# S5 rotations by half-partition products on VectorE, and another place for layer 0's last input block

**Profile.** One profiled execution on the slowest core, in us unless ns is written; L12 is line 12 of the kernel. 1 busy time (PEld: TensorE's weight loads), 2 busy tenths in 40 slices (PEclk: granted clock), 3 DMA queues, 4 the chain that ended last, 5 costly groups with the idle time before them and its releaser, 6 DMA issues.

```text
span 1478.5 us, 19582 instructions
## 1 busy us (share of the span) xinstructions
PE 1398.3 (95%) x7079; PEld 1185.0 (80%) x7079; DVE 1170.9 (79%) x1040; ACT 951.4 (64%) x839; POOL 153.4 (10%) x194
## 2 busy tenths in 40 slices
PE   7879899998998799999999999999999999999994
PEld 6757899997787688878888888888888887888883
DVE  5785588445575788998888898889898888889884
ACT  5433534344453677877787787787787777778772
POOL 4921428000300100000000000000000000000001
PEclk9979999999989899999999999999999999999997
DMA  7343587784632899999999999999999999999992
GB/s 279 122 109 116 166 252 247 250 262 149 173 122 71 301 380 388 342 385 397 390 345 394 396 333 396 393 339 395 393 347 385 395 385 349 394 387 349 394 377 102
DMA packets 201216, 449.07 MB, mean 304 GB/s; under 512 B 10224, under 2 KB 33232, under 8 KB 201008
## 3 DMA queue, kind: packets, MB, share of 16 engines
q1 hardware_dynamic: 198320, 441.24, 82.3%
q0 software_dynamic: 2848, 7.21, 2.0%
HBM read 427.85 MB, written 19.40 MB: 303 GB/s over the span
## 4 chain that ended last, share of the span: by engine, by line
PE 86%; DVE 4%; POOL 4%; ACT 3%; DMA 2%; issue 1%; SPq 0%; ACTq 0%; POOLq 0%; DVEq 0%
PE psum L1490 27%; PE psum L1492 27%; PE psum L1491 27%; PE psum L1798 2%; DVE wlo L1322 1%; ACT whi L929 1%; DMA par<-in_params 1%; PE psum L1597 1%; PE psum L1596 1%; PE psum L1479 1%; ACT L929 1%; PE psum L1759 0%; DMA ya<-scratch_rows,row 0%; PE psum L1769 0%; POOL zT L583 0%
## 5 line engine op out<-in xcount | busy, mean ns | idle before, releaser
L1322 DVE TENSOR_TENSOR wlo<-ringM,whi 128x2048 fp32r<-128x2048 f32 x240 | 547.6, 2292 | 87.5 <-ACT whi L929 87.5
L929 ACT ACTIVATE whi<-ringM 128x2048 fp32r<-128x2048 f32 x240 | 458.3, 1915 | 91.3 <-PE psum L1492 91.2
L1490 PE MATMUL psum<-whi,xgh 128*128 128x512 f32 x896 | 354.4, 395 | 6.6 <-DVE wlo L1322 6.6
L1492 PE MATMUL psum<-whi,xgl 128*128 128x512 f32 x896 | 349.4, 390 | 0.0
L1491 PE MATMUL psum<-wlo,xgh 128*128 128x512 f32 x896 | 348.7, 389 | 0.0
L1322 DVE TENSOR_TENSOR wlo<-ringA,whi 128x2048 fp32r<-128x2048 f32 x96 | 219.3, 2290 | 16.6 <-ACT whi L929 16.0
L1003 DVE TENSOR_TENSOR llo<-ringA,lhi 128x1024 fp32r<-128x1024 f32 x122 | 146.2, 1240 | 103.5 <-ACT lhi L782 103.1
L782 ACT ACTIVATE lhi<-ringA 128x1024 fp32r<-128x1024 f32 x122 | 122.5, 1054 | 155.0 <-PE psum L1492 147.3
L1490 PEld LDWEIGHTS psum<-whi,xgh 128*128 128x128 f32 x896 | 168.3, 188 | 42.6 <-DVE wlo L1322 9.6
L1492 PEld LDWEIGHTS psum<-whi,xgl 128*128 128x128 f32 x896 | 168.1, 188 | 36.0
L929 ACT ACTIVATE whi<-ringA 128x2048 fp32r<-128x2048 f32 x96 | 184.0, 1917 | 19.9 <-PE psum L1492 19.9
(11 more groups left out here) (276 smaller groups left out, 1713.9 us busy)
## 6 DMA issues: line engine op xcount, KB each, us to landing
ringM<-in_moe_w_up SPq DMA_DIRECT2D x96, 1024.0 KB, 9.0
ringM<-in_moe_w_down SPq DMA_DIRECT2D x80, 1024.0 KB, 7.9
ringM<-in_moe_w_gate SPq DMA_DIRECT2D x64, 1024.0 KB, 9.0
ringA<-in_moe_w_gate SPq DMA_DIRECT2D x48, 1024.0 KB, 7.7
ringA<-in_moe_w_down SPq DMA_DIRECT2D x32, 1024.0 KB, 8.6
ringA<-in_w_in SPq DMA_DIRECT2D x20, 1024.0 KB, 5.4
ringA<-in_moe_w_up SPq DMA_DIRECT2D x16, 1024.0 KB, 6.4
ringA<-in_ffn_w_gate SPq DMA_DIRECT2D x11, 1024.0 KB, 6.2
```

What stands on the lines that cost most here:

```text
L929: s.activation(whi[:, mt % RS, :], ringM[mt % RM], ACT.Copy).then_inc(whi_ready, 1)
L1322: v.tensor_tensor(wlo[:, mt % RS, :], ringM[mt % RM], whi[:, mt % RS, :].bitcast(F32), ALU.subtract).then_inc(wlo_ready, 1)
L1490: m(o, ah, bh, start=start, stop=False, skip_group_check=True)
L1492: return m(o, al, bh, start=False, stop=stop, skip_group_check=True)
```

**Timings so far.**

- median of three runs: 1478.96 us (1478.89 to 1483.48)
- profiled execution, its own time: 1480.3 us
- its span: 1478.5 us
- PE busy: 1398.3 us (95%)
- DVE busy: 1170.9 us (79%)
- ACT busy: 951.4 us (64%)
- POOL busy: 153.4 us (10%)
- granted TensorE clock, mean: 0.975

**Reference program.**

```python
abar_re = mag * jnp.cos(lam_im * dt)
abar_im = mag * jnp.sin(lam_im * dt)
...
x_re = jnp.einsum('bsgc,gpc->bsgp', uf, bb_re)
x_im = jnp.einsum('bsgc,gpc->bsgp', uf, bb_im)
...
_, _, h_re, h_im = lax.associative_scan(combine, (at_re, at_im, x_re, x_im), axis=1)
y = (jnp.einsum('gcp,bsgp->bsgc', c_re.astype(f32), h_re)
     - jnp.einsum('gcp,bsgp->bsgc', c_im.astype(f32), h_im)
     + d_skip.astype(f32).reshape(S_GROUPS, S_GROUP) * uf)
```

**Patch.** Both permutation products and the matrix go. VectorE reads the chunk inputs from PSUM directly, and writes the product with the sine of one half of the partitions to the other half, in two instructions of 64 partitions; the sign of the sum after each turn is changed to fit. In layer 0, block 3 of the input projection runs right after the chunk products and ahead of the query and key transposes; ScalarE's evictions and VectorE's low parts of it are moved to match, the latter ahead of the query and key norms; and GpSimd takes the root of those norms inside the table, ahead of its steps of 8 and 16.

```diff
-            def rotation(l):
+            def rotation(l, between=None):
...
                 for n, cnt in ((1, 1), (2, 2), (4, 4), (8, 8), (16, 15)):
+                    if n == 8 and between:
+                        between()
                     powers(g, lk, tmp, cosT, sinT, GROUPS, n, cnt)
...
+                def qk_root():
+                    pool.wait_ge(ssq_ready, l + 1)
+                    inv_root(st[:, 32:48], st[:, 16:32], 16, 1.0 / HD, EPS, rq_ready)
+
                 if l == 0:
-                    rotation(0)
-
-                pool.wait_ge(ssq_ready, l + 1)
-                inv_root(st[:, 32:48], st[:, 16:32], 16, 1.0 / HD, EPS, rq_ready)
+                    rotation(0, qk_root)
+                else:
+                    qk_root()
...
-                if l:
-                    blk(l, 2)
+                blk(l, 2 if l else 3)
 
                 for q in range(2):
                     act.wait_ge(qkT_ps, 4 * l + q + 1)
                     s.activation(qkT[:, 2 * q:2 * q + 2, :].rearrange("p a b -> p (a b)"), PB[2 + q],
                                  ACT.Copy).then_inc(qkT_ready, 1)
-                blk(l, 3)
+                if l:
+                    blk(l, 3)
...
+                if l == 0:
+                    low_l(BASE[l] + 8)
+                    low_l(BASE[l] + 9)
                 dve.wait_ge(rq_ready, l + 1)
...
-                v.tensor_copy(flat(xsb), PB[6]).then_inc(x_sb, 1)
-                dve.wait_ge(x_sb, l + 1)
                 dve.wait_ge(rot_ready, l + 1)
-                lk.add(v.tensor_tensor(flat(t1), flat(xsb), flat(cosT), ALU.mult))
-                low_l(BASE[l] + 8)
-                dve.wait_ge(perm_ps, 2 * l + 1)
-                lk.add(v.tensor_tensor(flat(t2), PB[7], flat(sinT), ALU.mult))
+                lk.add(v.tensor_tensor(flat(t1), PB[6], flat(cosT), ALU.mult))
+                for lo, to in ((0, 64), (64, 0)):
+                    lk.add(v.tensor_tensor(flat(t2)[to:to + 64], PB[6][lo:lo + 64], flat(sinT)[lo:lo + 64], ALU.mult))
+                if l:
+                    low_l(BASE[l] + 8)
                 lk.wait()
-                lk.link(v.tensor_tensor(flat(t1), flat(t1), flat(t2), ALU.add))
+                lk.link(v.tensor_tensor(flat(t1), flat(t1), flat(t2), ALU.subtract))
...
-                low_l(BASE[l] + 9)
+                if l:
+                    low_l(BASE[l] + 9)
...
                 lk.add(v.tensor_tensor(flat(t1), flat(G), flat(cosT), ALU.mult))
+                for lo, to in ((0, 64), (64, 0)):
+                    lk.add(v.tensor_tensor(flat(t2)[to:to + 64], flat(G)[lo:lo + 64], flat(sinT)[lo:lo + 64], ALU.mult))
                 low_l(BASE[l] + 10)
-                dve.wait_ge(perm_ps, 2 * l + 2)
-                lk.add(v.tensor_tensor(flat(t2), PB[6], flat(sinT), ALU.mult))
                 lk.wait()
-                v.tensor_tensor(Hs[:, :, 1:NCH + 1], t1, t2, ALU.subtract).then_inc(hs_ready, 1)
+                v.tensor_tensor(Hs[:, :, 1:NCH + 1], t1, t2, ALU.add).then_inc(hs_ready, 1)
...
                     block_of(l, 2, 3)
-
-                pe.wait_ge(x_sb, l + 1)
-                pe.wait_ge(K_raw, 4 * l + 4)
-                m(PB[7], C("swap"), xsb.rearrange("p a b -> p (a b)"), start=True, stop=True).then_inc(perm_ps, 1)
+                else:
+                    pe.wait_ge(proj_ready, PR + 4)
+                    block_of(l, 3, 4, [0])
...
+                if l == 0:
+                    block_of(l, 3, 4, [1])
                 pe.wait_ge(qk_ready, 4 * (l + 1))
                 pe.wait_ge(proj_ready, PR + 6)
                 turn_qk(QC, 2)
                 turn_qk(QC + 256, 3)
-                block_of(l, 3, 4)
-                pe.wait_ge(scan_ready, l + 1)
-                m(PB[6], C("swap"), G.rearrange("p a b -> p (a b)"), start=True, stop=True).then_inc(perm_ps, 1)
-
+                if l:
+                    block_of(l, 3, 4)
```

More of the change, by code:

```diff
@@ L51 @@
 for _name, _n in (("ident", 128), ("mhalf", 16), ("mone", 16), ("euler", 16), ("sg", 2),
-                  ("swap", 128), ("tri", 128), ("ones", 128), ("iota", 128),
+                  ("tri", 128), ("ones", 128), ("iota", 128),
                   ("cosA", 16), ("sinA", 16), ("cosR", 64), ("sinR", 64), ("count", 384), ("mask", 384),
@@ L57 @@
 NCONST = _at
-NFIRST = CO["swap"][0]
+NFIRST = CO["tri"][0]
 PO = {}
@@ L81, in constants @@
     put("ident", np.eye(P))
-    put("swap", np.eye(P)[(p + 64) % P])
     put("tri", p[:, None] < p[None, :])
@@ L206, in trunk @@
         U = take("U", GROUPS, NCH)
-        xsb = take("xsb", GROUPS, NCH)
         t1 = take("t1", GROUPS, NCH)
@@ L300, in trunk @@
             sem("prepT_ps"), sem("prepT_ev"), sem("K_raw"), sem("K_ready"), sem("toep_in"))
-        x_ps, x_sb, scan_ready, hs_ready, y_ps = (
-            sem("x_ps"), sem("x_sb"), sem("scan_ready"), sem("hs_ready"), sem("y_ps"))
-        perm_ps, gelu_ready, y_out, z_in = sem("perm_ps"), sem("gelu_ready"), sem("y_out"), sem("z_in")
+        x_ps, scan_ready, hs_ready, y_ps = sem("x_ps"), sem("scan_ready"), sem("hs_ready"), sem("y_ps")
+        gelu_ready, y_out, z_in = sem("gelu_ready"), sem("y_out"), sem("z_in")
         y_out_sp = sem("y_out_sp")
@@ L1492, in three, with block_of @@
                 return m(o, al, bh, start=False, stop=stop, skip_group_check=True)
-            def block_of(l, b, idx):
+            def block_of(l, b, idx, khs=(0, 1)):
                 b0 = {4: 4, 0: 0, 1: 2, 2: 4, 3: 0}[b]
-                for kh in range(2):
+                for kh in khs:
                     k = BASE[l] + 2 * idx + kh
@@ L1514, in block_of @@
                                              xnh[:, kc, :], xnl[:, kc, :], a_, z_)
-                    if kh == 0:
-                        last.then_inc(tile_used, 1)
-                last.then_inc(tile_used, 1)
+                    last.then_inc(tile_used, 1)
             for l in range(2):
```

**Predicted.** TensorE was taken as the limit except for a 10.3 us hole in layer 0; 1479.0 - 5.4 (earlier output products) - 1.0 (layer 1's first permutation product) was given as 1472.5 us, range 1467.5 to 1477.

**Outcome.** About level: a run takes 0.16% less time than it did.

The changed kernel took 1478.56 us (median of 20 runs, 1476.78 to 1480.8); the kernel before, on the same chip, 1480.0 us (20 runs, 1478.82 to 1486.08). The ratio is 0.9984, 95% interval 0.9977 to 0.9992: faster by 0.08 to 0.23%. By the medians the gain is 1.4 us, by these two ratios 2.4 and 0.9 us, and the second interval takes in 1; 6.5 us were forecast.

What follows compares the result with a forecast made beforehand.

Steps and rivals of the forecast that it cites:

- the rotation table ends 9.5 us later than before: Layer 0, GpSimd: root ends near 73 us, then 9.6 us of table plus 2 us of collisions, ending near 84.5, not 75.
- These 5.4 us: Layer 0: state near 98.1 us instead of 102.05, so output products start near 98.2 instead of 103.59, 5.4 us earlier.
- slower story: Layer 0 table: GpSimd instructions wait out VectorE ones, state ten microseconds later, TensorE at low clock, about 1483 us; chance 0.03.
- The first permutation product of layer 1 gives back its 1.02 us, the second nothing: Layer 1, TensorE: it never waits at the first, saving 1.02 us; the second precedes a wait for ScalarE's evictions, saving nothing.

**Why the prediction missed its size.**

Main cause: in layer 0 the changed kernel wins 5.25 us and gives back 5.61. TensorE starts the 64 small products of the S5 output 27.74 us after the first chunk product in place of 32.99, but it comes to them out of three waits (3.4, 1.1 and 3.3 us), and the granted clock is 0.50 through all of them in place of 0.87, so that they take 13.76 us and not 8.15. With the waits filled by products that nobody reads, the clock was 1.00 up to the first output product, and that kernel took 0.9962 of the time of the one before, against 0.9994 for the changed kernel on the same chip: 4.7 us. Its one trace is of its slowest execution, and there the products end only 1.0 us earlier. With a smaller fill the products started after 27.72 us, took 11.05 us in place of 13.76 and ended 2.7 us earlier, and the kernel had 0.9973 in another set of runs. The whole change moved the kernel from 1480.0 to 1478.56 us, where 1472.5 us and a range of 1467.5 to 1477 were forecast. The new start has no part in that gain in either of the changed kernel's two traces: the output products end 41.50 and 41.58 us after the first chunk product, in the kernel before 41.14.

Point by point:

- *GpSimd and VectorE hold each other up, and the rotation table ends 9.5 us later than before.* Right: it was 9.0 us. Small table products took 1.31 us beside VectorE's low parts and 0.31 without them; the root ended at 71.74 us and the table at 82.71, which is 73.3 and 84.3 when the 1.55 us are added by which this execution was ahead from the start; forecast were 73 and 84.5. The Trainium skill says in "SBUF — State Buffer", section "Who interferes with whom", that a VectorE instruction with two operands in SBUF contends with a GpSimd instruction that reads SBUF. The trace agrees: the 1.31 us stand beside a subtraction of two SBUF tiles, VectorE's low parts.
- *The output products, 64 small products behind the state that VectorE makes, start 5.4 us earlier.* Right: 5.25 us. From the end of the table to the state VectorE took 13.9 us, where 13.6 were counted. VectorE's chain gates them: with 2.36 us of low parts moved behind it they started 2.3 us earlier still, and the kernel came to 0.9966 of the one before.
- *These 5.4 us reach the end.* Here it failed. The term was taken from the start of the products, with their duration of before (8.15 us) held fixed. The prediction named a low clock, but only in its slower story. The trace of before had the two facts that were needed: TensorE comes to the products soon after 11.5 us of dense work (granted clock 0.95), and even so the clock falls near their end, at 109.6 us (pairs of 0.39 us up to there, of 0.61 behind). The change moves the dense block ahead and puts waits between. The new order alone, with the permutation products kept, started the output products 5.66 us earlier, ended the output products after 41.10 us (before: 41.14) and took 1.0001 of the time.
- *The first permutation product of layer 1 gives back its 1.02 us, the second nothing.* From the profile before to the one after, the distance from the first chunk product of layer 1 to its first score fell from 30.36 to 29.41 us, by 0.95 us, as forecast. Over the whole of layer 1's mixer it is not so simple. From its first chunk product to the transposes of the next norm, the six profiled executions with half products took 83.4 to 83.6 us (three of them) or 86.9 us (three); the kernel before took 85.8 us and the one with the new order alone 85.9. The three short ones and the kernel before had 16.2 us for the chunk products and the block behind them (granted clock 0.89 in the kernel before), the three long ones and the new order alone 17.8 us (0.81). Compared like with like, layer 1 wins 2.3 us or loses 1.0, by where the clock falls in that execution. How often either happens was not measured, so how the measured gain comes about stays open.
- *The half products cost VectorE little.* The prediction counted them only in the new order, where on one chip they had 0.9994 and the new order without them, on another, 1.0001 (the intervals overlap). In the old order they cost: with the half products alone the kernel was 1.8 us slower than before (1.0012, interval 1.0003 to 1.0021). In the trace of before the permutation product keeps TensorE at work, in layer 0, between a wait of 10.3 us and the dense block; without it TensorE waited 2.6 us for VectorE's low parts, the block began 0.6 us later, ran longer (12.7 us against 11.7, from its first product to its evictions), and the output products took 10.25 us and ended 3.7 us later. How much of that is the missing product and how much the clock's own change from one execution to the next is open.
- *Sum and chances.* 1479.0 - 5.4 - 1.0 is 1472.6, not 1472.5, which changes nothing. 0.73 on faster by over 0.3% was too much for a sum whose largest term was one shifted start on an engine whose speed depends on what it did just before.

The Trainium skill, in "TensorE: Matmul & The Clock Gate", section "What's actually happening", has TensorE at 1.2 GHz when idle or cold and at 2.4 GHz when busy. The clock of 0.54 behind the first wait, with further waits in that stretch, agrees with it. But the 13.76 us in which TensorE was busy to 100% and stayed at 0.50 do not fit "busy", and in the kernel before the clock fell within these products, near 109.6 us, with no wait. Here the measurement decides.

**What to carry to other kernels.**

A start that is moved forward on TensorE is worth its shift only if the work behind it runs at the same granted clock. Read PEclk over the stretch and ask what TensorE did just before: here dense work moved away from in front of many small products, with waits in its place, took their clock along. And a small product on TensorE that looks like pure cost, such as a permutation, can stand where the engine would wait; before it is handed to another engine, look at what will stand in its place.

**What the runs showed of the hardware.**

- The granted clock did not come back through the small products: 64 fp32 products of 32 columns, without a break, stayed at 0.50 for 13.76 us. Entered at full clock they ran at 0.39 us a pair and turned to 0.61 after 3.3 us (smaller fill of the waits) and after about 6 us (kernel before).
- The same code meets another clock from one execution to the next: in the two traces of the changed kernel layer 0's last input block, right behind the chunk products, took 11.0 and 12.6 us up to the transposes.
- While TensorE waited for 3.3 us the granted clock still read 1.00; it was 0.54 in the 8.8 us behind that wait, in which the engine was busy for half of the time.
- VectorE wrote one half of the partitions to the other in 0.70 us for 64x512 fp32, as long as a product of 128x512 (0.69 us): half of the partitions saved no time, so the two halves cost twice a full product, both with a source in PSUM (1.41 us) and with SBUF alone (1.40 us).
